# The overflow branch of VectorE ahead of the last expert's sums, and one product ahead of a spread

### What is the reference?

```python
def reference(...):
    h = x
    for layer in range(DEPTH):
        h = h + parallel_mixer(...)
        h = h + memory_cross_attention(...)
        hn = rms_norm(h, ffn_norm_w[layer])
        if layer % 2 == 0:
            h = h + swiglu(hn, ffn_w1[layer // 2], ffn_w2[layer // 2])
        else:
            h = h + moe_ffn(hn, moe_router[layer // 2], moe_w1[layer // 2], moe_w2[layer // 2])
    return rms_norm(h, final_norm_w)

def swiglu(x, w1, w2):
    gate, up = jnp.split(x @ w1, 2, axis=-1)
    return (jax.nn.silu(gate) * up) @ w2

def moe_ffn(x, router_w, w1, w2):
    ...
    top_logit, top_idx = lax.top_k(logits, TOP_K)
    gates = jax.nn.softmax(top_logit, axis=-1)
    ...
    yb = lax.map(expert_group, (xb, blk_expert)).reshape(cap, d)
    yb = yb * slot_gate[:, None].astype(yb.dtype)
    y = jnp.zeros_like(xt).at[slot_tok].add(yb)
```

### Which lines change?

TensorE does the last product of the second half before it spreads the first half. VectorE reads the flag and comes to its branch right after its last weight split; the last expert's sums are a function that stands behind the join, or, with the flag set, once in the branch for the first pass and once behind the join for the second. In it both low parts come before the four sums. Its waits count from the flag's register (0 or 1) in place of a constant.

```diff
@@ TensorE
                             second_product(W2_CHUNKS - 2, (1,)).then_inc(w_used, 1)
+                            second_product(W2_CHUNKS - 1, (1,)).then_inc(w_used, 1)
                             spread_half(0)
-                            second_product(W2_CHUNKS - 1, (1,)).then_inc(w_used, 1)
                             pe.wait_ge(ffn_added, 2 * NE * (p + 1))
                             spread_half(1)
@@ VectorE
                 two_experts(NE // 2 - 1, True)
-                if p == 0:
-                    dve.wait_ge(routed_ok, 1)
-                    more = dve.value_load(over_flag[0:1, :].bitcast(U32), min_val=0, max_val=1)
+            def last_outputs(p):
+
                 for half in range(2):
                     c = slice(half * 512, (half + 1) * 512)
-                    dve.wait_ge(last_hi, 2 * p + half + 1)
+                    dve.wait_ge(last_hi, p * 2 + (half + 1))
                     V.tensor_tensor(yl[:, c], pb[:, 2 + half, :], yh[:, c].bitcast(F32),
                                     ALU.subtract).then_inc(last_lo, 1)
+                for half in range(2):
+                    c = slice(half * 512, (half + 1) * 512)
                     for t in range(NT):
-                        dve.wait_ge(last_spread, 4 * p + 2 * half + t + 1)
+                        dve.wait_ge(last_spread, p * 4 + (2 * half + t + 1))
                         V.scalar_tensor_tensor(out=h[:, t, c], in0=pb[:, 4 + 2 * half + t, :],
                                                scalar=gates[:, t, NE:NE + 1], in1=h[:, t, c],
                                                op0=ALU.mult, op1=ALU.add).then_inc(last_added, 1)
-                dve.wait_ge(last_added, 4 * (p + 1))
-                return more if p == 0 else None
-
-            more = experts(0)
+                dve.wait_ge(last_added, p * 4 + 4)
+
+            experts(0)
+            dve.wait_ge(routed_ok, 1)
+            more = dve.value_load(over_flag[0:1, :].bitcast(U32), min_val=0, max_val=1)
             with dve.If(more):
+                last_outputs(0)
                 for c in range(HRING):
                     first_chunk(1, c)
                 experts(1)
-                dve.wait_ge(sq_act, squares[0] + 2)
-
-            squares_of_tile()
+
+            last_outputs(more)
+            squares[0] += 1
+            dve.wait_ge(sq_act, more + squares[0])
             V.scalar_tensor_tensor(out=ssq[:, 0:2], in0=ssq[:, 0:2], scalar=EPS, in1=ssq[:, 2:4], op0=ALU.add,
                                    op1=ALU.add).then_inc(ss_ready, 1)
```

### What does the profiler show before the change?

How to read it: one execution, slowest core, us unless ns; L and a number is a source line. 1 busy time by engine, 2 the same in 40 slices (tenths; PEclk the granted TensorE clock), 3 DMA queues, 4 the chain that set the end, 5 groups by cost and what they waited for, 6 DMA issues and landing times.

```text
span 1503.3 us, 21505 instructions
## 1 busy us (share of the span) xinstructions
PE 1470.7 (98%) x8395; PEld 1278.8 (85%) x8395; DVE 1172.6 (78%) x1150; ACT 943.4 (63%) x963; POOL 52.2 (3%) x58
## 2 busy tenths in 40 slices
PE   7999999999999999998999999999999999999996
PEld 7989898999889989897788888888888888888884
DVE  6878655555447878656998989989989899898995
ACT  6656444444437654444777778777787777777774
POOL 0031000000000121000000000000000000000000
PEclk9999999999999999999999999999999999999998
DMA  8443443545545433534799989999999999999993
GB/s 310 141 140 113 168 166 115 168 172 193 188 163 211 141 113 128 181 126 155 291 361 383 342 340 363 358 383 347 355 353 350 380 359 342 364 348 378 362 361 124
DMA packets 54477, 388.40 MB, mean 258 GB/s; under 512 B 6000, under 2 KB 6256, under 8 KB 8176
## 3 DMA queue, kind: packets, MB, share of 16 engines
q1 hardware_dynamic: 53840, 384.98, 68.7%
q10 hardware_dynamic: 544, 2.10, 0.4%
HBM read 386.00 MB, written 1.05 MB: 257 GB/s over the span
## 4 chain that ended last, share of the span: by engine, by line
issue 53%; PE 43%; DVE 2%; DMA 1%; ACT 0%; POOL 0%; POOLq 0%; SPq 0%; DVEq 0%
PE pb L1059 12%; PE pb L1061 12%; PE pb L1060 12%; PE pb L1207 1%; PE pb L1289 1%; PE pb L1309 1%; DMA arena<-in_mem 1%; PE pb L1040 1%; DMA raw<-in_lin_w 1%; DVE xTl L1636 0%; DVE wlo L1587 0%; PE pb L1299 0%; PE pb L1266 0%; PE pb L1265 0%; PE pb L1158 0%
## 5 line engine op out<-in xcount | busy, mean ns | idle before, releaser
L2177 DVE TENSOR_TENSOR wlo<-raw,whi 128x2048 fp32r<-128x2048 f32 x175 | 400.3, 2291 | 47.7 <-ACT whi L961 45.8
L961 ACT ACTIVATE whi<-raw 128x2048 fp32r<-128x2048 f32 x175 | 335.5, 1919 | 131.9 <-PE pb L1061 131.9
L1587 DVE TENSOR_TENSOR wlo<-raw,whi 128x2048 fp32r<-128x2048 f32 (+1 forms) x101 | 226.0, 2246 | 133.0 <-ACT whi L602 132.6
L1059 PE MATMUL pb<-whi,mTh 128*128 128x512 f32 x768 | 305.0, 397 | 1.9 <-DVE wlo L2177 1.9
L1061 PE MATMUL pb<-whi,mTl 128*128 128x512 f32 x768 | 300.1, 391 | 0.0
L602 ACT ACTIVATE whi<-raw 128x2048 fp32r<-128x2048 f32 (+1 forms) x101 | 190.0, 1884 | 172.7 <-PE pb L1061 166.1
L1059 PE MATMUL pb<-xTh,whi 128*128 128x256 f32 x736 | 210.1, 285 | 2.6 <-DVE xTl L1624 1.2
L2177 DVE TENSOR_TENSOR kvXr<-kvX,whi 128x2048 fp32r<-128x2048 f32 x86 | 196.7, 2291 | 19.3 <-ACT whi L961 17.7
L1060 PE MATMUL pb<-xTl,whi 128*128 128x256 f32 x736 | 208.2, 283 | 0.0
L1061 PE MATMUL pb<-xTh,wlo 128*128 128x256 f32 x736 | 208.2, 283 | 0.0
L1060 PE MATMUL pb<-wlo,mTh 128*128 128x512 f32 x528 | 205.6, 389 | 0.0
(11 more groups left out here) (341 smaller groups left out, 2196.1 us busy)
## 6 DMA issues: line engine op xcount, KB each, us to landing
raw<-in_ffn_w SPq DMA_DIRECT2D x209, 1024.0 KB, 4.8
kvX<-in_ffn_w SPq DMA_DIRECT2D x88, 1024.0 KB, 4.8
raw<-in_lin_w SPq DMA_DIRECT2D x64, 1024.0 KB, 4.9
raw<-in_lin_w SPq DMA_DIRECT2D x4, 536.0 KB, 5.8
arena<-in_mem ACTq DMA_DIRECT2D x2, 1024.0 KB, 8.3
h<-in_x SPq DMA_DIRECT2D x1, 1024.0 KB, 5.1
out<-xn SPq DMA_DIRECT2D x2, 512.0 KB, 3.1
consts<-in_con SPq DMA_DIRECT2D x1, 838.0 KB, 13.9
```

The costliest lines, as they stand in the source:

```text
L961: nc.scalar.activation(whi[:, (MOE0 + c) % HRING, :], xraw_slots[c % XRING], ACT.Copy).then_inc(hi_ready, 1)
L1059: nc.tensor.matmul(o, lh, rh, start=first, stop=False)
L1587: V.tensor_tensor(wlo[:, m % RING, c], raw[:, m % RING, c], whi[:, m % HRING, c].bitcast(F32), ALU.subtract).then_inc(lo_ready, 1)
L2177: V.tensor_tensor(xlo_slots[c % XRING], xraw_slots[c % XRING], whi[:, (MOE0 + c) % HRING, :].bitcast(F32), ALU.subtract).then_inc(lo_ready, 1)
```

### How fast was the old version?

| what | before |
|---|---|
| median of 3 runs | 1505.49 us |
| the profiled execution's own time | 1505.83 us |
| its span in the profile | 1503.3 us |
| TensorE busy | 1470.7 us, 98% |
| VectorE busy | 1172.6 us, 78% |
| ScalarE busy | 943.4 us, 63% |
| mean granted TensorE clock | 0.996 of full speed |
| output stores, from issue to landing | 2 of 512 KB, 3.1 us |

### Faster or slower?

New time over old: 0.9978, so close to no change.

| what | before | after |
|---|---|---|
| median of 12 runs | 1504.09 us (1503.57 to 1505.95) | 1500.93 us (1500.45 to 1502.34) |
| the profiled execution's own time | 1505.83 us | 1502.08 us |
| its span in the profile | 1503.3 us | 1499.8 us |
| TensorE, VectorE, ScalarE busy | 1470.7, 1172.6, 943.4 us | 1470.4, 1172.5, 944.0 us |
| mean granted TensorE clock | 0.996 | 0.997 |

The change makes the kernel 3.16 us faster, a ratio of 0.9978 with a 95% interval of 0.9971 to 0.9986. No engine does less work: the busy times are the same within 0.6 us. What went is idle time in the last 20 us. Of the 12 runs of the kernel before, eight lie between 1503.57 and 1504.19 us and four between 1505.32 and 1505.95; two of the three runs that the prediction started from were among these four, so that the median of all 12 is 1.40 us under theirs.

The account below looks back on a forecast made before the run. The change acts only on the serial tail, the last 20 us: 2.3 us (gap) plus 0.7 us (order) gain 3.0 us at the join, less some 0.4 us at ScalarE, 2.6 us in all: 1502.9 us, range 1501.6 to 1504.8.

Parts of the forecast that it names:

- a loss at ScalarE's branch: Behind ScalarE's squares: its own branch, if also 3 us, makes it ready 1 us after the root; some 0.4 us lost.
- the new order: TensorE's last product before the first spread: second half comes forward, four sums end near 1491.95 instead of 1492.68; gain 0.7 us.
- the idle time ahead of the join: VectorE's 3.08 us gap before the join, released by no engine; put down to the branch standing there; 2.3 us gain.
- delay the first low part: On VectorE: the moved branch makes the first low part start 0.7 to 1.7 us late, at about 1486.4 to 1487.4.
- The price: VectorE's moved branch: 3.08 us, plus up to 1 us for the flag's load, a guess.
- TensorE's reordered products: Six products of 0.23 us, done first on TensorE, hide most of the first low part's delay.
- the bound: Whole kernel: 0.2%, or 3.0 us; chances faster 0.32, within 0.2% 0.64, slower 0.04.
- its sum at the join: VectorE's join: 2.3 us from the gap plus 0.7 us from the order, 3.0 us in all.
- The way to the other side: Before the join: gap is tail start-up and stays; branch adds, sums end 0.3 us later, 1505.8 us; no separate chance.

### Why was the prediction right on the mechanism and wrong on the size?

The prediction was 1502.9 us, in a range of 1501.6 to 1504.8; the kernel took 1500.93 us, below the range. It is 1.97 us off: 1.40 us is the starting point, and 0.57 us is gain that the forecast lacked, some 0.4 us by a loss at ScalarE's branch that didn't come and 0.17 us by the new order. In what follows the join is VectorE's addition of the squares behind the last expert's four sums, and a low part is what VectorE makes of half an output before TensorE spreads it.

- **That the idle time ahead of the join is VectorE's branch over the second pass: right, and shown.** This is the main cause: it makes 2.29 of the 3.17 us by which the first store is issued earlier, counted from VectorE's last weight split. With the branch alone moved ahead of the sums, the gap fell from 3.08 to 0.79 us and the join came 2.28 us earlier; with the order alone changed, the gap stayed at 3.20 us. A short branch added behind the sums cost nothing that can be seen, so the price belongs to the far jump. The fetch of instructions moved with the branch, and where VectorE's fetch stands alone, its next instruction came 2.08 us behind it (1484.41 to 1486.49, with the branch held until the last split had ended). The Trainium skill, in "Runtime: NRT & Kernel Launch", section "Instruction fetch mechanics", says that instructions are fetched ahead in sequence only, and that a taken branch to a target outside the small window held on chip must first have that page fetched by DMA. By that rule the far jump stalls and the short one doesn't; the traces agree, with a gap of 3.08 us for the one and a branch inside 0.66 us of waiting for the other.
- **That the branch would delay the first low part by 0.7 to 1.7 us: wrong.** It wasn't delayed (2.39 us of idle time ahead of it, 2.38 before). The price was about right: with the branch held until the last split had ended, flag and branch took 4.04 us, where the prediction had 3.08 and up to 1. What failed is the start. The prediction let the branch begin where the split ends; VectorE began on it while the split ran, with the fetch 1.96 us behind the split's start. 4.04 us from that start end at 1484.68, by this estimate 0.65 us before the low part could start anyway (1485.33). The Trainium skill, in "Perfetto Trace Analysis", section "DVE / Act Engine Instruction", has a sequencer that is ready for its next instruction once the present one is pushed into the wait queue, ahead of its execution; the fetch inside the split, at 1482.60, agrees. The miss cost the forecast nothing: even with the low part 1.65 us late the kernel took 1500.83 us. TensorE's reordered products hid most of the delay, as predicted; they left TensorE idle for 0.34 us, and the sums came no later because the second low part stands ahead of them.
- **That the new order is worth 0.7 us: right, a little low.** The fourth sum ended 0.87 us earlier behind the last split, 0.91 us with the order changed alone.
- **That ScalarE's own branch would take back 0.4 us: the step that failed in the sum.** The prediction gave that branch VectorE's 3 us and had ScalarE ready 1 us behind the root that GpSimd takes of the joined squares. In the kernel after, ScalarE was idle for 2.15 us in all, and its tile started 0.23 us behind VectorE's (1494.30 against 1494.07) where it was 0.06 us before. Both stores were issued within 0.84 us, as before, and the first 3.17 us earlier, so nothing was lost there. It isn't a phantom, though: in the execution profiled with the branch alone moved, ScalarE was idle for 3.15 us, its tile started 1.22 us behind VectorE's, and the second store's issue began 1.09 us behind the first in place of 0.42.
- **The starting point: the largest part of the miss.** 1505.49 us was the median of three runs that lay from 1503.92 to 1505.95; twelve runs gave 1504.09 and 31 runs, beside the experiments, 1503.96. Two of the three happened to lie above 1505.3, as only four of the twelve did; that was bad luck, though the three runs alone showed a spread of 2.03 us. The range reached 1.3 us down from the forecast, less than the 1.40 us of the starting point alone. By the ratio, 0.9978, the kernel is faster by a little over 0.2%, the bound that the prediction put just past its sum at the join; the interval (0.9971 to 0.9986) holds both sides of it.
- **The way to the other side**, that the gap is the tail's own start-up and stays, fell with the branch moved alone: the gap shrank to 0.79 us. Nor would the sums have ended later, as it had them: with the first low part 1.65 us late the fourth sum still ended 0.89 us earlier behind the split than before.

### What carries over to other kernels?

A branch that isn't taken into a large rare path can still be a far jump for the engine that skips it; here it cost 3.1 us. Look for a gap with no releaser in front of a join, with an instruction fetch inside, and move the branch to where the engine runs ahead of its data. Ask for such a move not only how long the idle time is but how early the engine can start on the branch: without a wait for the engine's own result, the running instruction, here a weight split of 2.29 us, hid part of the jump as well. Then look at the branches of the other engines, which can stand next on the path. When the whole gain is a few microseconds out of 1500, the spread of three runs is as large as the question, and the tail should be measured from a fixed instruction in the trace.

### What did the runs show of the hardware?

- A far jump on VectorE cost 3.08 to 3.20 us from the last result to the next instruction. With the load of a flag from on-chip memory ahead of it, it was 4.04 us, with the fetch 1.97 us behind the split's end and the next instruction 2.08 us behind the fetch.
- The idle time of ScalarE with its own branch, whose code is the same in all these kernels, was 2.15 us in the kernel after, 1.98 us with the short branch added, 1.99 us with VectorE's branch held, and 3.15 us in the execution with VectorE's branch alone moved. The first three end with GpSimd's root, so they bound the branch from above; only the last ends with no releaser. What makes it longer there wasn't tried. With VectorE's branch out of the way, it is ScalarE's that stands nearest to the path.
- Waits that count from a register cost nothing that can be seen: the four sums, each behind such a wait, took 2.72 us in a row in the kernel after, and 2.72 us with constants and the order alone changed.
